# Two reorderings in the opening of a two-layer transformer trunk: the weight split of slab 4 on ScalarE, and the forget gate against the query's low part on VectorE

## What was changed

On ScalarE, the split of slab 4's weights (the high part, 128x1024) moves from ahead of the load of the Ln table and the gate's Ln to behind them. On VectorE, the gate's last step (`projected(None, "fa", FA)`: one subtraction and four `k2` writes) moves from behind the low part of `qa0` to ahead of it. No operation is added or removed.

```diff
@@ -1756,9 +1756,9 @@
             split_slab(3)
             projected(0, EVEN[0][0], 0)
             gate_function(0)
-            split_slab(4)
             nc.scalar.activation(spare[:, 1:2], ones[:, 0:1], ACT.Ln)
             gate_function(1)
+            split_slab(4)
             projected(1, EVEN[2][0], 2)
             gate_rounded()
             load_exp()
@@ -2565,8 +2565,8 @@
             take_slab(2, HD ** -0.5)
             gate_after_log()
             take_slab(3)
+            projected(None, "fa", FA)
             projected(1, EVEN[2][0], 2)
-            projected(None, "fa", FA)
             projected(2, EVEN[3][0], 3)
             take_slab(4)
             projected(3, EVEN[4][0], 4)
```

## The computation

```python
def _even_mixer(h, w_in, b_f, sinks, w_out, rel_bias):
    B, S, _ = h.shape
    proj = h @ w_in
    qa, ka, va, fa, qb, kb, vb = _split(proj, EVEN_SIZES)
    log_f = jax.nn.log_sigmoid((fa + b_f).astype(jnp.float32))
    F = jnp.cumsum(log_f, axis=1)
    out_a = _blocked_causal_attn(qa.reshape(B, S, N_A, HEAD_DIM), ka.reshape(B, S, N_A, HEAD_DIM),
                                 va.reshape(B, S, N_A, HEAD_DIM), F)
...
# in _blocked_causal_attn, for each block of 128 queries
        logits = jnp.einsum("bqhd,bshd->bhqs", qb, k).astype(jnp.float32) * scale
        if log_f_cum is not None:
            Fq = blk[2].astype(jnp.float32).transpose(0, 2, 1)
            logits = logits + Fq[..., None] - F_keys[:, :, None, :].astype(jnp.float32)
```

## Where the time went without the edit

| | |
|---|---|
| time, median of 3 runs | 1151.99 us (1151.73 to 1152.1) |
| the profiled execution: its own time | 1151.73 us |
| the profiled execution: its span | 1149.9 us |
| TensorE (PE) busy | 1113.6 us, 97% of the span |
| VectorE (DVE) busy | 878.0 us, 76% |
| ScalarE (ACT) busy | 615.2 us, 53% |
| GpSimd (POOL) busy | 387.0 us, 34% |
| mean granted TensorE clock | 0.998 |

### Its profile

One profiled execution on the slowest core, in us unless ns is written; L12 is line 12 of the kernel. 1 busy time (PEld: TensorE's weight loads), 2 busy tenths in 40 slices (PEclk: granted clock), 3 DMA queues, 4 the chain that ended last, 5 costly groups with the idle time before them and its releaser, 6 DMA issues.

```text
span 1149.9 us, 16553 instructions
## 1 busy us (share of the span) xinstructions
PE 1113.6 (97%) x6033; PEld 942.9 (82%) x6037; DVE 878.0 (76%) x1485; ACT 615.2 (53%) x1094; POOL 387.0 (34%) x313
## 2 busy tenths in 40 slices
PE   7999999999999999999999999999999999999996
PEld 5788887788989989989967778888878888888885
DVE  6867687788678668668868998756778687787686
ACT  6777586555254344354475377854454453443443
POOL 2443333541141140151175365435521321311400
PEclk9999999999999999999999999999999999999999
DMA  5233331541521422431222100205322424315212
GB/s 167 77 114 100 103 121 42 165 128 38 180 77 50 171 75 72 146 90 56 83 65 64 37 2 28 78 24 165 115 68 86 152 56 150 98 45 183 73 37 91
DMA packets 142226, 105.55 MB, mean 92 GB/s; under 512 B 9078, under 2 KB 122017, under 8 KB 142162
## 3 DMA queue, kind: packets, MB, share of 16 engines
q1 hardware_dynamic: 140892, 104.61, 29.7%
q10 hardware_dynamic: 1270, 0.13, 0.1%
HBM read 102.56 MB, written 6.35 MB: 95 GB/s over the span
## 4 chain that ended last, share of the span: by engine, by line
PE 78%; DVE 12%; ACT 6%; issue 3%; DMA 1%; POOL 1%; SPq 0%; ACTq 0%; DVEq 0%
PE bank L816 24%; PE bank L817 23%; PE bank L818 23%; ACT probs L1594 2%; PE bank L1024 1%; DVE score L2528 1%; DVE probT_l L2056 1%; DVE best L2524 1%; PE bank L1026 1%; PE bank L1036 1%; PE bank L1037 1%; DVE bank L2405 1%; ACT ur L1343 1%; ACT wh L1343 1%; DMA score<-in_x 1%
## 5 line engine op out<-in xcount | busy, mean ns | idle before, releaser
L1864 POOL TENSOR_TENSOR wl<-raw,wh 128x512 fp32r<-128x512 f32 x212 | 287.3, 1378 | 588.0 <-ACT wh L1343 556.7
L816 PE MATMUL bank<-ur,wh 128*128 128x512 f32 (+1 forms) x624 | 237.9, 381 | 1.1 <-POOL wl L1864 0.9
L818 PE MATMUL bank<-ur,wl 128*128 128x512 f32 (+1 forms) x624 | 236.1, 378 | 0.0
L817 PE MATMUL bank<-ur,wh 128*128 128x512 f32 x560 | 218.0, 389 | 0.0
L1343 ACT ACTIVATE wh<-raw 128x1024 fp32r<-128x1024 f32 x107 | 111.9, 1053 | 122.2 <-PE bank L818 117.5
L816 PEld LDWEIGHTS bank<-ur,wh 128*128 128x128 f32 x624 | 117.4, 188 | 24.6 <-issue 3.4
L818 PEld LDWEIGHTS bank<-ur,wl 128*128 128x128 f32 x624 | 117.4, 188 | 22.1
L817 PE MATMUL bank<-xhl,wh 128*128 128x512 f32 (+1 forms) x344 | 127.4, 370 | 0.0
L816 PE MATMUL bank<-ur 128*128 128x256 f32 (+3 forms) x352 | 117.5, 334 | 6.6 <-ACT probs L1594 2.6
L817 PEld LDWEIGHTS bank<-ur,wh 128*128 128x128 f32 x560 | 105.2, 188 | 21.5 <-issue 0.5
L816 PE MATMUL bank<-xhl,wh 128*128 128x512 f32 x280 | 113.2, 404 | 1.8 <-POOL wl L1864 1.3
(11 more groups left out here) (304 smaller groups left out, 2537.8 us busy)
## 6 DMA issues: line engine op xcount, KB each, us to landing
raw<-in_w_mlp SPq DMA_DIRECT2D x64, 512.0 KB, 4.0
raw<-in_w_in_e SPq DMA_DIRECT2D x18, 512.0 KB, 3.8
probs<-in_w_mlp SPq DMA_DIRECT2D x16, 512.0 KB, 4.5
rstd_qk<-in_w_mlp SPq DMA_DIRECT2D x16, 512.0 KB, 3.8
sq<-in_w_mlp SPq DMA_DIRECT2D x16, 512.0 KB, 4.7
raw<-in_w_in_o SPq DMA_DIRECT2D x10, 512.0 KB, 3.6
raw<-in_w_out_e SPq DMA_DIRECT2D x8, 512.0 KB, 3.8
score<-in_w_mlp SPq DMA_DIRECT2D x8, 512.0 KB, 6.1
```

The costliest lines, as they stand in the source:

```text
L816: mm(dst, lhs[0], rhs[0], start=start, stop=False, skip_group_check=not check)
L817: mm(dst, lhs[0], rhs[1], start=False, stop=False, skip_group_check=not check)
L818: return mm(dst, lhs[1], rhs[0], start=False, stop=stop, skip_group_check=not check)
L1864: return nc.gpsimd.tensor_tensor(dst, a, b, ALU.subtract)
```

## Forecast, written ahead of the run

TensorE, busy for 97% of the span, was taken to set the end. Terms of -1.2 us (two waits gone), +0.2 (slab 4) and +0.4 (contention and later wait) summed to -0.6 us: 1151.4 us, range 1149.9 to 1153.0.

## Timing with the edit

New time over old: 1.0062, so slower.

| | before | after |
|---|---|---|
| time, median of 5 runs | 1152.10 us (1151.73 to 1154.00) | 1160.20 us (1157.49 to 1161.36) |
| span of the profiled execution | 1149.9 us | 1157.9 us |
| mean granted TensorE clock of it | 0.998 | 0.994 |

The changed kernel is slower: ratio 1.0062, 95% interval 1.0046 to 1.0079, that is some 7 us; the medians are 8.1 us and the two profiled spans 8.0 us apart. It was forecast at 1151.4 us.

What follows compares the result with a forecast made beforehand.

Steps and rivals of the forecast that it cites:

- TensorE's waits decide: TensorE, 36 to 52 us: busy 97% of the span, reachable waits 0.20 us before head 0's scores, 1.02 before slab 5.
- The swap starts `prepare(0)` earlier: GpSimd: the swap alone brings `prepare(0)` to about 41.0 us, slab 5's split end to about 44.2; at most 1.2 us gained.
- Slab 4 comes 0 to 0.7 us later: GpSimd's split of slab 4, delayed by the ScalarE move, ends between 36 and 37.5 us; TensorE wants it at 36.75.
- The low part of `qa0` holds the scores for some tenths: VectorE: it now meets `prepare(0)` and slab 5's split; +0.4 us for contention and the later wait together.
- The scores of head 1 wait for head 0's exponentials: TensorE behind slab 5: exponentials' start hangs on slab 4's end, so part of the gain becomes a wait; within +0.4 us.
- The strongest way to slower: Contention doubles gate's steps and `qa0`'s low part; scores and exponentials 1 to 2 us later, 1153.4 us; slower's chance 0.07.

## Afterwards

### Why the prediction was wrong

The main cause of the loss (ratio 1.0062, some 7 us): the VectorE swap put the low part of the query slab `qa0`, which the scores of head 0 need, behind the gate's last step, and thereby into the moment in which that same step releases a chain of GpSimd's work, `prepare(0)` (the query rows of head 0) and at once behind it the four halves of the weight splits of slabs 5 and 6. One of the two subtractions of the low part, 0.69 us long by itself, was shut out until the last split half was done and took 6.07 us. TensorE, which sets the end, stood still for 5.72 us, and its clock was at half for the first 5 us after that.

Point by point:

- **TensorE's waits decide.** Right as a bound on the gain. The prediction looked for the change's worth in two waits of 0.20 and 1.02 us on TensorE. Both hung on the chain gate, `prepare(0)`, split of slab 5, and they were the whole gain to be had. In the changed kernel the second is gone, and the first has become a wait of 5.72 us for VectorE: nothing in the argument bounded the loss.
- **The swap starts `prepare(0)` earlier.** Foretold for 41.0 us instead of 42.36; it came at 42.16. The 1.39 us of the swap were real, but the ScalarE move took most of them back: the moved split of slab 4's weights ran on GpSimd from 33.89 to 36.88 us, beside two steps of the gate that went from 0.68 us each to 1.66 and 1.63, while a third, now free of it, fell from 1.40 to 0.42. Net +0.95 us. With the move alone the scores came 0.95 us later and the ratio was 1.0009 (0.9995 to 1.0023), no measurable change.
- **Slab 4 comes 0 to 0.7 us later.** It came 0.27 us later, all of it already there before slab 4: cost nil, inside the forecast.
- **The low part of `qa0` holds the scores for some tenths.** This is the step that failed: a term of 0.4 us, for contention and a later wait together, where the scores waited 5.72 us. The prediction saw that the subtractions would meet `prepare(0)` and the split, and that such work slows beside GpSimd. It sized that by one row, a pair that took 2.76 us beside GpSimd and 1.39 alone, and read it as a rate: everything takes twice as long. Here it was no rate. That pair was one subtraction of 2.06 us, begun 1.5 us before the end of the splits (46.61 against 48.12 us), and one of 0.69 us. The slowed subtraction of the changed kernel began 5.5 us before the end of the splits (42.78 against 48.30 us). Both ended some 0.55 us after the last split half, though GpSimd went straight on to the query rows of head 1. The rows that the prediction itself cited gave the length: 0.76 us of `prepare(0)` and 5.02 us of two splits without a gap between them. Three runs bear it out. With the subtractions ahead of `prepare(0)` they took 1.39 us; with GpSimd paused after the first split the second one took 3.63 us and ended 0.55 us after the pause began; with no pause it took 6.07 us and ended 0.56 us after the second split.
- **The scores of head 1 wait for head 0's exponentials.** Not seen in the changed kernel, where head 0 itself was late and TensorE slow behind it: TensorE had no wait there. With the wait before head 0 filled by extra matmuls it was 0.44 us.
- **The strongest way to slower.** Named as contention that doubles the gate's steps and the low part, with 1153.4 us: the right place, priced at a fifth of the loss, since it too rested on a doubling, and given a chance of 0.07.
- **The clock was not in the sum.** The granted clock had been 1.00 over the whole stretch before, and the prediction priced TensorE's matmuls as fixed. With 24 idle-filling matmuls in the wait the clock stayed at 1.00 and the scores of head 1 came 2.0 us sooner after those of head 0 (7.41 against 9.45 us); 1.7 us of the span were won (the ratio fell from 1.0062 to 1.0032, which is more). So of the 6.30 us lost up to head 2, 1.6 are the clock's and 4.7 the wait's and its cause's.

The two parts are not alike: the swap alone gave 1.0051 (1.0035 to 1.0068), both together 1.0062, which by their intervals are not told apart. On TensorE, from slab 4 to the scores of head 2, the swap lost 4.30 us, both together 6.30. With one wait more, which let the low part go first, both together lost 0.95 us there, and 1.0022 (1.0007 to 1.0037) in time. That wait undid the gain that the swap was for: `prepare(0)` started at 43.44 us, later than the 42.36 of the kernel before.

The Trainium skill, SBUF — State Buffer, section Who interferes with whom, states that VectorE instructions with two SBUF inputs contend with GpSimd's reads, and that the shared pair of ports is an exclusive lock, so that the loser "fully blocks" and is not throttled. The trace agrees on the block (6.07 us for an instruction of 0.69). By the same section the lock is held for an instruction. That too agrees with 39 VectorE instructions of the kernel before, each over 0.3 to 1.1 us after the GpSimd instruction that they met, though another followed at once. It does not agree for the low part: the block outlasted four instructions of about 1.2 us each, and a memset that reads nothing, 0.14 us long, did not end it (6.15 us). There the measurement decides.

The first of the two subtractions was not slowed (0.69 us): it started 0.07 us ahead of `prepare(0)`, which took 1.25 us instead of 0.76.

What stays open: why this subtraction did not get in between two split halves, as a step of the gate did beside slab 4's split (1.66 us), and why it did get in when the query rows of head 1 followed the splits. By the kernel's code the low part of `qa0`, and that of `ka1` which took 2.06 us, read one half of the partitions and write the other, and the gate's step reads and writes the same ones; no run varied this. Nor is it shown why the clock fell a second time at 672 us, at a cost of 1.0 us: the wait ahead of it, 2.59 us, stands at the same length in all eight profiled kernels, and the clock over 660 to 680 us was 1.00 in the kernel before and with the swap alone, and 0.83 to 0.91 in the other six.

### What to carry to other kernels

Before moving a short VectorE subtraction of two SBUF tiles that the critical engine waits for, write down what GpSimd does at its new time, instruction by instruction. Most VectorE instructions with two SBUF inputs here waited for one of GpSimd's instructions only; the worst case is all that is left of its chain of subtractions, and the risk is priced by that and not by a factor. A step that releases a long chain on GpSimd should stand behind the short work that it could shut out, or GpSimd should wait for that work: the added wait took 4 to 5 us off the changed kernel. And a forecast that TensorE waits some microseconds more has to add its half clock behind the wait.

### What the runs showed of the hardware

- A VectorE `tensor_tensor` of 64x512 with both inputs in SBUF, 0.69 us by itself, took 6.07, 6.10 and 6.15 us beside a GpSimd chain of five or six instructions that ends in four `tensor_tensor` of 128x512, and 3.63 us beside one that ends in two. It ended some 0.55 us after the last of these, whether GpSimd then went on with a `tensor_scalar` of 64x512 (1.20 us instead of 0.78) or paused. In the kernel before, 39 other VectorE instructions with two inputs waited for one GpSimd instruction only and then held up the next: a split half took 1.74 us instead of 1.26 beside one of them (205.07 us). GpSimd's `prepare(0)` beside it took 1.25 us instead of 0.76.
- TensorE's granted clock was 0.50 (1.2 GHz) from 48 to 54 us, from the last microsecond of an idle stretch of 5.72 us on, and 1.00 throughout when dummy matmuls filled it. It also fell (0.88 over 46 to 60 us) in one execution behind waits of 1.19 and 1.05 us, and not in another behind 1.17 and 1.05. The Trainium skill, TensorE: Matmul & The Clock Gate, section What's actually happening, states that the throttled state is the default and activity releases it. The filled kernel agrees (1.00 over 46 to 60 us).
- Ten runs of the filled kernel lay within 1.2 us of each other, those of the three kernels timed beside it over 3.7 to 4.8 us. That the spread is the clock's falls is an inference; only one execution of each was profiled.
